# Seven-product gate projections laid over the heads of a mixer, and a branch turned round on ScalarE

### Which function is being tuned?

```python
(gq, gk, gv, gg, glr_f, glr_b, rq, rk, rv, rg, m_gla, m_ret) = split_columns(h @ w_in)
# four GLA heads, four retention heads; scans forward and backward over the tokens
o_gla = rmsnorm(o_f + flip(o_b), gla_norm) * jax.nn.silu(heads(gg, GLA_HEADS))
o_ret = head_groupnorm(r_f + flip(r_b)) * jax.nn.silu(heads(rg, RET_HEADS))
y = jax.nn.sigmoid(m_gla) * (o_gla @ w_branch_gla) + jax.nn.sigmoid(m_ret) * (o_ret @ w_branch_ret)
```

### What does the change do?

The eight gate tiles become four pairs `ga0` to `ga3`, each one product with seven block products. `ga0` runs ahead of head 0. Each later pair is spread over two heads: products 1 to 3 in the even head, 4 to 7 in the odd one; over heads 6 and 7 lie products 1 to 4 of `mg0`, whose last three run behind head 7. VectorE's steps for a pair are taken apart and put between its work on the heads. The modulation's four tiles now lie two behind `ga1` and two behind `ga2`; GpSimd's start still hangs on the fourth head's cumulated decays. These are written into banks of the values and of a spare, by halves. On ScalarE all that follows the experts moves into the arm `over == 0`, and the overflow loop into the other arm, which then repeats the code that follows.

```diff
-ADA_BEHIND = {"gk": 1, "gv0": 2, "gv1": 2, "rk": 2, "rv0": 2, "rv1": 2, "rq": 1, "gate": (0, 1, 1, 1, 1, 0, 0, 0)}
+ADA_BEHIND = {"gk": 1, "gv0": 2, "gv1": 2, "rk": 2, "rv0": 2, "rv1": 2, "rq": 1, "ga0": 0, "ga1": 2, "ga2": 2, "ga3": 0}
...
-    sums.append("fac0")
-    tile("gate0")
-    ada(ADA_BEHIND["gate"][0])
-    for i in range(7):
-        if i + 1 < HEADS:
-            sums.append(f"fac{i + 1}")
-        tile(f"gate{i + 1}")
-        ada(ADA_BEHIND["gate"][i + 1])
+    for p in range(4):
+        pair(f"ga{p}")
+        ada(ADA_BEHIND[f"ga{p}"])
...
-            pool.wait_ge(sum_ready, NO["fac3"] + 1)
+            pool.wait_ge(cum_ready, HEADS)
...
+            def gate_copied(p, n):
+
+                if p > 0 and n < 2:
+                    act.wait_ge(act_step, gate_at[2 * p - 2 + n])
+                part_copied(f"ga{p}", n, [parts_g], [parts_g[:, 3, :]])
+
+            def gate_silus(p, odd):
+
+                act.wait_ge(sum_taken, NO[f"ga{p}.3"] + 1)
+                if p > 0:
+                    act.wait_ge(values_taken, 2 * p - 1 + odd)
+                for j in range(NT):
+                    act.activation(gate[odd][:, j, :], parts_g[:, ((3, 0), (2, 1))[odd][j], :], ACT.Silu).then_inc(act_step, 1)
+                    gate_at[2 * p + odd] = step.one()
...
+            decays(0, 0)
+            gate_copied(0, 0)
+            decays(0, 1)
+            gate_copied(0, 1)
+            gate_copied(0, 2)
+            gate_silus(0, 0)
+            gate_silus(0, 1)
+            for i in range(0, 8, 2):
+                p = i // 2 + 1
+                if p < 4:
+                    gate_copied(p, 0)
                 else:
-                    preload(ACT.Sqrt)
-                    act.wait_ge(head_var, 1)
-                    act.activation(hr[:, :], hv[:, :], ACT.Sqrt).then_inc(head_root, 1)
+                    part_copied("mg0", 0, [parts_m], [sig[0][:, 0, 0:256]])
+                if i + 1 < HEADS:
+                    decays(i + 1, 0)
+                    decays(i + 1, 1)
+                else:
+                    partners_copied(i + 1)
+                if i > 0:
+                    gate_silus(i // 2, 1)
+                for n in (1, 2):
+                    if p < 4:
+                        gate_copied(p, n)
+                    else:
+                        act.wait_ge(act_step, gate_at[7])
+                        part_copied("mg0", n, [parts_m], [sig[0][:, 0, 0:256]])
+                if i + 2 < HEADS:
+                    decays(i + 2, 0)
+                    decays(i + 2, 1)
+                elif i < 6:
+                    partners_copied(i + 2)
+                if p < 4:
+                    gate_silus(p, 0)
...
+            def after_experts():
+
+                preload(ACT.Sqrt)
...
+            counts = (step, taken, sq, loads)
+            at = [c.n for c in counts]
+            with act.If(over == 0):
+                after_experts()
+            with act.Else():
+                for c, n in zip(counts, at):
+                    c.n = n
...
-            preload(ACT.Sqrt)
...
+            def folded_begun(name, w0, w1, acts, features=False):
+
+                at, part, fold = folded_at(name)
+                assert at == done.n
+                for _ in range(4):
+                    done.one()
+                product = product_of(at, acts, features)
                 product(2, lambda h, f, k: h[:, k, 0:128], w0[:, 0:4, :], True).then_inc(part_ready, 1)
+
+            def folded_second(name, w0, w1, acts, features=False):
+
+                at, part, fold = folded_at(name)
+                product = product_of(at, acts, features)
                 pe.wait_ge(rows_folded, FOLDED_ROWS[name])
                 product(0, lambda h, f, k: f[:, 3, k, :], w1[:, 4:8, :], True).then_inc(part_ready, 1)
                 pe.wait_ge(part_taken, part + 1)
                 product(2, lambda h, f, k: h[:, 4 + k, 0:128], w0[:, 4:8, :], False).then_inc(part_ready, 1)
+
+            def folded_fourth(name, w0, w1, acts, features=False):
+
+                at, part, fold = folded_at(name)
+                product = product_of(at, acts, features)
                 pe.wait_ge(part_taken, part + 2)
                 pe.wait_ge(weights_folded, fold + 1)
                 product(0, lambda h, f, k: f[:, 0, k, :], w0[:, 0:4, :], False).then_inc(sum_ready, 1)
+
+            def folded_ended(name, w0, w1, acts, features=False):
+
+                at, part, fold = folded_at(name)
+                product = product_of(at, acts, features)
                 pe.wait_ge(weights_folded, fold + 3)
                 product(1, lambda h, f, k: f[:, 1, k, :], w1[:, 4:8, :], True).then_inc(sum_ready, 1)
                 pe.wait_ge(part_taken, part + 3)
                 product(2, lambda h, f, k: f[:, 2, k, :], w1[:, 0:4, :], True).then_inc(sum_ready, 1)
                 pe.wait_ge(weights_folded, fold + 4)
                 product(3, lambda h, f, k: h[:, 4 + k, 128:256], w0[:, 4:8, :], True).then_inc(sum_ready, 1)
+
+            def folded(name, w0, w1, acts, features=False):
+
+                folded_begun(name, w0, w1, acts, features)
+                folded_second(name, w0, w1, acts, features)
+                folded_fourth(name, w0, w1, acts, features)
+                folded_ended(name, w0, w1, acts, features)
...
             def before_factors(i):
-                b = fresh(f"fac{i}")
+                forth, back = cumulated(i, 0), cumulated(i, 1)
+                if i > 1:
+                    pe.wait_ge(values_taken, i - 1)
                 c = slice(128 * i, 128 * i + 128)
-                pe.matmul(b[:, 0:256], la[:, 2, 0, c], cum[:, 0:256], start=True, stop=False)
-                pe.matmul(b[:, 128:256], la[:, 3, 0, c], cum[:, 0:128], start=False, stop=True)
-                pe.matmul(b[:, 256:512], la[:, 3, 1, c], cum[:, 128:384], start=True, stop=False)
-                mm = pe.matmul(b[:, 256:384], la[:, 2, 1, c], cum[:, 256:384], start=False, stop=True)
-                mm.then_inc(sum_ready, 1)
+                pe.matmul(forth, la[:, 2, 0, c], cum[:, 0:256], start=True, stop=False, skip_group_check=True)
+                pe.matmul(forth[:, 128:256], la[:, 3, 0, c], cum[:, 0:128], start=False, stop=True, skip_group_check=True)
+                pe.matmul(back, la[:, 3, 1, c], cum[:, 128:384], start=True, stop=False, skip_group_check=True)
+                mm = pe.matmul(back[:, 0:128], la[:, 2, 1, c], cum[:, 256:384], start=False, stop=True, skip_group_check=True)
+                mm.then_inc(cum_ready, 1)
 
             before_factors(0)
-            token_rows("gate0", tile(), hl)
-            pool_tiles(ADA_BEHIND["gate"][0])
+            heads_in = [(hl, folds_h)]
+            folded("ga0", tile(), tile(), heads_in)
...
+                if i % 2 == 0:
+                    w = tile(), tile()
+                    folded_begun(name, *w, heads_in)
+                else:
+                    folded_fourth(name, *w, heads_in)
...
-                if i < 7:
-                    token_rows(f"gate{i + 1}", tile(), hl)
-                    pool_tiles(ADA_BEHIND["gate"][i + 1])
+                if i % 2 == 0:
+                    folded_second(name, *w, heads_in)
+                else:
+                    if i < 7:
+                        folded_ended(name, *w, heads_in)
+                        pool_tiles(ADA_BEHIND[name])
                 pe.wait_ge(scores_taken, i + 1)
                 if i >= 2:
...
-            folded("mg0", tile(), tile(), [(hl, folds_h)])
+            folded_ended("mg0", *w, heads_in)
...
+            def gates_summed(name):
+
+                at, part, fold = folded_at(name)
+                p, b = parts_g, part_banks(at, 0)
+                dve.wait_ge(sum_taken, at)
+                dve.wait_ge(sum_ready, at + 1)
+                dve.wait_ge(part_taken, part + 2)
+                S(dve.tensor_tensor(p[:, 1, :], b[0], p[:, 1, :], ALU.subtract))
+                step.one()
+                dve.wait_ge(sum_ready, at + 2)
+                S(dve.tensor_tensor(p[:, 2, :], b[1], p[:, 0, :], ALU.add))
+                step.one()
+                settle()
+                dve.wait_ge(sum_ready, at + 3)
+                S(dve.tensor_tensor(p[:, 0, :], b[2], p[:, 2, :], ALU.add))
+                step.one()
+                settle()
+                dve.tensor_tensor(p[:, 2, :], b[0], p[:, 2, :], ALU.add).then_inc(sum_taken, 1)
+                dve.tensor_tensor(p[:, 1, :], p[:, 1, :], p[:, 0, :], ALU.add).then_inc(sum_taken, 2)
+                dve.wait_ge(sum_ready, at + 4)
+                dve.tensor_tensor(p[:, 0, :], p[:, 0, :], b[3], ALU.subtract).then_inc(sum_taken, 1)
+
+            dve.wait_ge(sum_ready, NO["sg3"] + 1)
+            rows_fold(hl, folds_h, ((0, 4),))
+            w = ring_tiles(PAIR_AT["ga0"])
+            weights_first("ga0", *w)
+            weights_third("ga0", *w)
             gla_factors(0)
+            weights_fourth("ga0", *w)
+            gates_summed("ga0")
...
```

(215 more changed lines are left out.)

407 lines of the change are left out of this document (271 added, 136 removed).

### Where does the old version spend its time?

One profiled execution on the slowest core, in us unless ns is written; L12 is line 12 of the kernel. 1 busy time (PEld: TensorE's weight loads), 2 busy tenths in 40 slices (PEclk: granted clock), 3 DMA queues, 4 the chain that ended last, 5 costly groups with the idle time before them and its releaser, 6 DMA issues.

```text
span 1127.0 us, 16975 instructions
## 1 busy us (share of the span) xinstructions
PE 1088.3 (97%) x6746; PEld 825.4 (73%) x6760; DVE 634.0 (56%) x1274; ACT 311.5 (28%) x719; POOL 223.7 (20%) x307
## 2 busy tenths in 40 slices
PE   7999999999999999999999998999898999999998
PEld 6789888898887888885555554478667859997443
DVE  1355345433666676544666666438876436767456
ACT  4370010026432312151111110253584332221000
POOL 0065597850690030000000000020031000000000
PEclk9999999999999999999999999999989999999999
DMA  9942333472256445578999999934301423445441
GB/s 381 425 185 113 149 150 149 154 305 75 75 187 264 183 152 195 201 294 315 425 425 426 424 425 425 409 124 165 136 1 60 165 75 129 171 149 205 169 149 38
DMA packets 35297, 243.69 MB, mean 216 GB/s; under 512 B 4000, under 2 KB 4256, under 8 KB 6544
## 3 DMA queue, kind: packets, MB, share of 16 engines
q1 hardware_dynamic: 33776, 236.29, 53.7%
q0 software_dynamic: 864, 4.16, 1.0%
q10 hardware_dynamic: 576, 2.11, 0.5%
HBM read 240.45 MB, written 2.10 MB: 215 GB/s over the span
## 4 chain that ended last, share of the span: by engine, by line
PE 83%; DVE 5%; DMA 4%; ACT 4%; issue 2%; SPq 1%; ACTq 0%; DVEq 0%
PE bank L1507 21%; PE bank L1504 11%; PE bank L1920 9%; PE bank L2279 9%; PE bank L1484 7%; DMA arena<-in_stream 4%; PE bank L1950 4%; PE bank L1555 4%; PE bank L1475 2%; PE bank L1871 1%; PE bank L1880 1%; PE bank L1714 1%; PE bank L2256 1%; PE bank L1766 1%; PE bank L1769 1%
## 5 line engine op out<-in xcount | busy, mean ns | idle before, releaser
L1507 PE MATMUL bank<-ring,arena 128*128 128x256 f32 x784 | 174.5, 380 | 1.8 <-ACT arena L1332 0.7
L1507 PEld LDWEIGHTS bank<-ring,arena 128*128 128x128 f32 x784 | 147.9, 190 | 22.8 <-ACT arena L1332 1.0
L744 POOL TENSOR_SCALAR ring<-ring,sc,consts 128x256 f32<-128x256 f32 x128 | 96.1, 765 | 96.5 <-DMA ring<-in_stream 50.5
L931 ACT ACTIVATE arena<-bank 128x256 f32<-128x256 f32 x90 | 32.5, 381 | 190.8 <-PE bank L1507 155.3
L1484 PE MATMUL bank<-ring,arena 128*128 128x256 f32 x320 | 71.0, 380 | 0.9 <-DMA ring<-in_stream 0.9
L1484 PEld LDWEIGHTS bank<-ring,arena 128*128 128x128 f32 x320 | 60.3, 190 | 10.2 <-DMA ring<-in_stream 1.4
L1504 PE MATMUL bank<-arena,ring 128*128 128x128 f32 x528 | 63.0, 275 | 0.0
L1504 PEld LDWEIGHTS bank<-arena,ring 128*128 128x128 f32 x528 | 61.7, 192 | 0.5
L1920 PE MATMUL bank<-ring,arena 128*64 128x256 f32 x512 | 57.2, 381 | 0.9 <-DMA ring<-in_stream 0.9
L1484 PE MATMUL bank<-ring,hTl 128*128 128x256 f32 x256 | 56.6, 379 | 0.0
L1920 PEld LDWEIGHTS bank<-ring,arena 128*64 128x64 f32 x512 | 36.4, 137 | 24.8 <-issue 8.0
(11 more groups left out here) (544 smaller groups left out, 2026.0 us busy)
## 6 DMA issues: line engine op xcount, KB each, us to landing
ring<-in_stream SPq DMA_DIRECT2D x163, 1024.0 KB, 7.3
arena<-in_stream SPq DMA_DIRECT2D x38, 1024.0 KB, 15.1
hTc<-in_stream SPq DMA_DIRECT2D x9, 1024.0 KB, 13.6
hTl<-in_stream SPq DMA_DIRECT2D x8, 1024.0 KB, 12.6
consts<-in_consts ACTq DMA_DIRECT2D x1, 1344.0 KB, 10.9
arena<-in_mem SPq DMA_DIRECT2D x2, 512.0 KB, 4.4
arena<-in_x SPq DMA_DIRECT2D x1, 1024.0 KB, 18.3
arena<-in_ctx SPq DMA_DIRECT2D x1, 1024.0 KB, 23.5
```

The source lines that it names most:

```text
L744: pool.tensor_scalar(wk, wk, scv[:, k, 0:1], ones[:, 0:1], ALU.mult, ALU.mult).then_inc(ada_step, 1)
L931: ins = act.activation((p[:, 0, :], p[:, 1, :], first)[n], b, ACT.Copy)
L1507: mm = pe.matmul(b, lhs(*source, k), rhs[:, k, :], start=(start and k == 0), stop=(k == 3), skip_group_check=True)
```

### How long did it take before?

| what | value |
|---|---|
| time before | 1129.45 us, median of 3 runs (1128.51 to 1133.3) |
| profiled execution | 1129.11 us, its span 1127.0 us, granted TensorE clock 0.997 |
| busy | PE 1088.3 (97%), PEld 825.4 (73%), DVE 634.0 (56%), ACT 311.5 (28%), POOL 223.7 (20%) |
| chain that ended last | PE 83%, DVE 5%, DMA 4%, ACT 4%, issue 2% |
| DMA | 243.69 MB, mean 216 GB/s |

### Did it help?

The kernel now needs 0.97% more time.

The changed kernel takes 1141.9 us (median of five runs, 1141.66 to 1142.7) against 1129.49 us before (1128.51 to 1134.48): 12.4 us slower, ratio 1.0097 with a 95% interval of 1.0079 to 1.0116. The profiled executions have spans of 1139.7 us and 1127.0 us.

What follows compares the result with a forecast made beforehand. TensorE was taken as the limit through the heads, against it the ring's stall for ga3. The terms -6.9 + 8.5 + 2.5 - 1.8 - 1 gave +1.3 us, so 1130.5 us, range 1124.5 to 1136.

Steps and rivals of the forecast that it cites:

- the wait for the slot: In head 4 TensorE, there at about 314 us, waits some 8.5 us for ga3, landed at about 322 us.
- Four pairs remove 6.9 us of TensorE's work: Through the heads a pair costs 12.1 us where two gate tiles cost 13.8; four pairs save 6.9 us.
- GpSimd's own time: Behind the fourth head's cumulated decays GpSimd needs 23 us for the first two modulation tiles.
- Head 7 at 2.5 us: The scores of head 7 are decayed no longer ahead of time, priced at 2.5 us.
- Behind the heads mg0's products moved forward pay in part: The 7.5 us chain from sigmoid through ScalarE's copies to the next mixing gate stays, starts earlier; moved products pay only partly.
- mg0's waits that vanish: Behind the heads, mg0's vanished waits give time back, about as much as head 7 costs; -1.8 us in the sum.
- The branch, 1 us at most: Behind the experts, ScalarE not jumping before its table load starts the next block earlier, by 1 us at most.

### Why was the prediction wrong?

The forecast was 1130.5 us (1124.5 to 1136), no change in the end; measured were 1141.9 us. **Main cause of the loss:** the last gate pair, ga3, waits for a ring slot that holds a modulation tile until GpSimd is through with it, and the clock falls behind the wait. TensorE stood 7.85 us in head 4 and lost 2.4 us more at the lower clock. With the slots given free at once and GpSimd kept busy, all else of the change left in, the next mixing gate begins 1.2 us late in place of 10.1, and the kernel took 1132.1 us, ratio to before 1.001 (0.9988 to 1.0032). Beside that, GpSimd's work crowds VectorE: with GpSimd idle as well the mixing gate begins 3.0 us early, and a single run took 1128.0 us. How the loss divides between the two is not settled: with the modulation's tiles a pair later, so that ga3 no longer waits for a slot, but GpSimd at its real work, the mixing gate is still 5.4 us late. So freeing the slot alone gave back 4.7 us in one run and 8.9 us in the other.

**The step that failed:** the wait for the slot stood in the forecast's sum, with 8.5 us, but the forecast let it end at about 322 us of the span, and it ended at 327.9 us. Heads 0 to 3 were taken to keep TensorE's pace and GpSimd to need 23 us, and neither did. What TensorE loses at the lower clock behind the wait had no term at all. Up to the next mixing gate the terms of the sum give -6.9 + 8.5 + 2.5 - 1.8 = +2.3 us, where +10.1 us were measured; the later end of the wait (5 to 6 us) and the clock (2.4 us) are nearly all of the difference. (1129.45 and the whole sum's +1.3 make 1130.75, which was put down as 1130.5; nothing hangs on it.) The heads alone thus bring the kernel out of the range: without the three later stretches of the profiled run it would stand some 9 us behind before.

- **Four pairs remove 6.9 us of TensorE's work.** Right: a product takes 1.73 us in both traces and the work fell by four. With GpSimd idle 3.0 us of it are seen at the next mixing gate; the rest went into three waits of about 1.6 us in the heads, where before all waits came to 1.7 us, and into waits behind the last head.
- **The wait for the slot, 8.5 us.** It was 7.85 us, at the place and from the cause foretold. But it was counted from a TensorE that arrives at 314 us and a tile that lands at 322 us; they were 320 and 327.9 us. Both were late together: the length of the wait came out right by that coincidence, and its end came 6 us late. GpSimd started at 296.7 us in place of about 294, needed 26.4 us in place of 23, and the load behind it took 4.8 us in place of 4.
- **Why heads 0 to 3 were late.** The cumulated decays start a chain through ScalarE's factors and VectorE's multiplications: from their end to the next scores it took 8.7 us in head 0 to 1 and 10.8 us in head 2 to 3. Before, a gate tile and the values, 10.4 us, covered it; in the even heads after it two products and the values do, 6.9 us. Head 1 then waited 1.60 us, and head 3, beside GpSimd, 3.72 us. The prediction had no term for it. Head 1's wait comes ahead of the fourth head's cumulated decays, and so it moved GpSimd's start and the end of the stall. Head 3's comes behind that start: in the changed kernel it makes TensorE arrive later at a tile that is not there yet, and it adds to the time only where the slot is free.
- **GpSimd's own time.** Its two tiles took 26.4 us, not 23 us, with VectorE busy for 20.4 us beside them in place of 11.9. The Trainium skill, page "SBUF — State Buffer", section "Who interferes with whom", says that a VectorE instruction with two SBUF inputs contends with a GpSimd instruction that reads SBUF; the trace agrees: VectorE's three multiplications of two SBUF operands took 1.90 us with GpSimd idle and 2.96 us beside it. That GpSimd's slower steps come from the same contention is likely, but was not shown by a run of its own.
- **The clock.** No term was set for it: 2.4 us behind the stall, at the 1.2 GHz level after 7.85 us in which TensorE did nothing. Moving the modulation's tiles a pair later did not escape such losses: that kernel still took 1137.6 us, with 3.7 us of wait in head 3, 4.1 us in head 7 and clocks of 0.76 and 0.72 behind them.
- **Head 7 at 2.5 us.** It waited 1.55 us for the decayed scores, where before it waited 1.00 us: over-priced.
- **Behind the heads mg0's products moved forward pay in part.** They paid nothing. The stretch from the last head to the next mixing gate fell from 21.6 to 15.5 us, by 6.1 us, but 6.9 us of mg0's work had only moved into heads 6 and 7. The sum credits 1.8 us for mg0's waits that vanish; before, those behind the heads were 0.83 us (0.42 and 0.41). They did go, and waits of 0.48 us for VectorE and 1.02 us for ScalarE came in their place.
- **The branch, 1 us at most.** The second block starts 0.9 us earlier, but the change's arm was not needed for it: with the old branch in the changed kernel it started 0.8 us earlier as well. The arm alone, put into the kernel before, measured a ratio of 0.9987 (0.997 to 1.0004).
- **Not settled:** 3.5 us of the profiled difference are three stretches of the second block at the lower clock. The profiled run of the kernel with the heads' change and the old branch lacked them, and its five runs spread from 1137.8 to 1142.6 us; the profiled run of the arms alone had them, and the ten runs of that kernel spread from 1127.7 to 1133.3 us. All five runs of the changed kernel lie within 1.1 us, at the upper end of what the heads' change gives with the old branch, and why they all do was not found.

### What carries over to other kernels?

A buffer slot that waits for a slow engine's work sets the place of everything that comes a ring's length behind it: when consumption is regrouped into pairs, follow each slot to what frees it, and let the slow engine's start and pace slip by what the change itself adds. Forecast when such a wait ends, not only how long it is. Work taken off the busiest engine is also cover taken from the chain that runs under it. Give an idle stretch of TensorE a second price for the lower clock that can follow it, as a range.

### What did the runs show of the hardware?

- After 7.85 us without work TensorE was granted 0.50 of its clock for the next 3.5 us. The length of a wait alone did not decide it: behind the same wait of 3.72 us in head 3 the next three products took 5.35 us at a clock of 1.00 in the changed kernel, and 6.39 us with a clock of 0.76 when the modulation's tiles lay a pair later. In the second block the same sixteen matmuls took 1.58 us in one execution and 2.93 us in another, after a stretch of the same length. The Trainium skill, page "TensorE: Matmul & The Clock Gate", part 1, says that the gate follows recent activity by a window that runs free of the kernel, and that the count of slow matmuls varies from run to run; these unequal clocks behind equal waits agree.
- Behind ScalarE's jump over the long arm stood 6.08 us of idle time ahead of its table load in one program and 0.82 us in another, with the same branch; where the code lies in the arm that is not jumped over it was 0.44 us. VectorE's branch, the same code in all of them, left 5.62 us of issue and then held up the second block's first products instead, in the kernel with the heads alone as in that with the arms alone. What sets the two jumps of ScalarE apart was not tried.
- Beside GpSimd's steps on the real tiles three multiplications of VectorE (128x512, two SBUF operands) took 2.96 us, beside steps of the same shape on a constant 2.03 us, and with GpSimd idle 1.90 us.
